# State space drive with high and low parts stacked in 128 rows

### What does this kernel compute?

```python
SSM_GROUPS, SSM_GROUP_CH, SSM_STATE = 16, 16, 64
def s5_glu(p_ssm, a_re, a_im, log_step, b_re, b_im, c_re, c_im, d_skip, w_val, w_gate):
    u = p_ssm.astype(jnp.float32).reshape(bsz, s, SSM_GROUPS, SSM_GROUP_CH)
    ...
    bu_re = jnp.einsum('bsgc,gpc->bsgp', u, bbar_re)
    bu_im = jnp.einsum('bsgc,gpc->bsgp', u, bbar_im)
    # an associative scan over time, y = Re(C x) + D u, GELU and GLU
```

### What was edited?

From step 2 on, a drive no longer takes its operands as they are. ScalarE copies the 32 input rows and their 32 rows of weights into fp32r (the high parts), VectorE subtracts these from the originals (the low parts), and the parts are put into two tiles of 128 rows, so that the four blocks of 32 rows hold high by high, low by high, high by low and low by low. One fp32r pass over all 128 rows then gives each of the two products. ScalarE makes the third and fourth block out of copies, the last two only when VectorE's low parts are there. The stacks lie in words of `mixw` whose weights are no longer used, and there is one pair of them for all steps. A semaphore `glu_act` is merged with `s_gla`, with counts to match.

```diff
+FIRST_STACK = 2
...
+        mixw_r = sb("mixw_r", [P, M_W], F32R)
...
+        ustack, wstack = mixw_r[:, 0:S], mixw_r[:, S:S + 2 * P]
+
+        def stack_rows(s):
+            g = s % 4
+            return [slice(32 * (g ^ i), 32 * (g ^ i) + 32) for i in range(4)]
+
+        def stack_weights(s):
+            return mixw[stack_rows(s)[0], W2_B + (s // 4) * 2 * P:W2_B + (s // 4 + 1) * 2 * P]
...
                 if s:
                     pe.wait_ge(s_rot, s)
+                if s >= FIRST_STACK:
+                    pe.wait_ge(stacked, 3 * (s - FIRST_STACK) + 3)
                 for im in range(2):
                     c = W2_B + ((s // 4) * 2 + im) * P
-                    last = mm(psum[:, im, :], mixw[r, c:c + P], ussm[r, s // 4, :], True, True)
+                    if s >= FIRST_STACK:
+                        last = mm(psum[:, im, :], wstack[:, im * P:im * P + P], ustack, True, True)
+                    else:
+                        last = mm(psum[:, im, :], mixw[r, c:c + P], ussm[r, s // 4, :], True, True)
                 last.then_inc(s_bu, 1)
...
+            def high_stack(s):
+                own, crossed, low_w, _ = stack_rows(s)
+                if s > FIRST_STACK:
+                    act.wait_ge(s_bu, s)
+                nc.scalar.activation(ustack[own, :], ussm[own, s // 4, :], ACT.Copy)
+                nc.scalar.activation(wstack[own, :], stack_weights(s), ACT.Copy).then_inc(stacked, 1)
+                nc.scalar.activation(ustack[low_w, :], ussm[own, s // 4, :], ACT.Copy)
+                nc.scalar.activation(wstack[crossed, :], stack_weights(s), ACT.Copy)
+
+            def copy_stack(s):
+                own, crossed, low_w, both_low = stack_rows(s)
+                act.wait_ge(stacked, 3 * (s - FIRST_STACK) + 2)
+                nc.scalar.activation(ustack[both_low, :], ustack[crossed, :].bitcast(F32), ACT.Copy)
+                nc.scalar.activation(wstack[both_low, :], wstack[low_w, :].bitcast(F32), ACT.Copy).then_inc(stacked, 1)
...
             nc.scalar.activation(gn_tok, psum[:, 3, 0:24], ACT.Sqrt, bias=cst2_eps, scale=1.0 / HD).then_inc(gn_act, 1)
+            high_stack(FIRST_STACK)
             for n in range(1, 3 * KD - 1):
                 gate(n)
                 if n + 3 < 3 * KD:
                     high_gate(n + 3)
+                if n % 3 == 1 and FIRST_STACK < (n + 5) // 3 < 8:
+                    high_stack((n + 5) // 3)
+                if n % 3 == 2 and FIRST_STACK <= (n + 4) // 3 < 8:
+                    copy_stack((n + 4) // 3)
...
+            def low_stack(s):
+                own, crossed, low_w, _ = stack_rows(s)
+                dve.wait_ge(stacked, 3 * (s - FIRST_STACK) + 1)
+                TT(ustack[crossed, :], ussm[own, s // 4, :], ustack[own, :].bitcast(F32), ALU.subtract)
+                low(wstack[low_w, :], stack_weights(s), wstack[own, :].bitcast(F32), stacked)
+
             for s in range(8):
                 rotate(s)
                 low_gate(3 * s + 2)
+                if s == 0:
+                    low_stack(FIRST_STACK)
+                elif FIRST_STACK < s + 1 < 8:
+                    low_stack(s + 1)
```

More of the change, by code:

```diff
@@ L237, in build @@
         with ExitStack() as whole:
-            h, ring, wdr, d2, hid, scr = (whole.enter_context(nc.sbuf_tensor(n, shape, F32)) for n, shape in (
+            h, ring, wdr, d2, hid, scr, mixw = (whole.enter_context(nc.sbuf_tensor(n, shape, F32)) for n, shape in (
                 ("h", [P, KD, S]),
@@ L243, in build @@
                 ("hid", [P, 24, S]),
-                ("scr", [P, 6720])))
+                ("scr", [P, 6720]),
+                ("mixw", [P, M_W])))
         h_lo = sb("h_lo", [P, KD, S], F32R)
@@ L250, in build @@
         scr_r = sb("scr_r", [P, 6720], F32R)
-        mixw = sb("mixw", [P, M_W])
+        mixw_r = sb("mixw_r", [P, M_W], F32R)
         gains = sb("gains", [P, LAYERS, G_W])
@@ L434, in build @@
         glu_mm = sem("glu_mm")
-        glu_act = sem("glu_act")
         ssm_y = sem("ssm_y")
@@ L565, in build @@
         s_cz = sem("s_cz")
+        stacked = sem("stacked")
+        ustack, wstack = mixw_r[:, 0:S], mixw_r[:, S:S + 2 * P]
[4 more added lines that the diff above has]
+            return mixw[stack_rows(s)[0], W2_B + (s // 4) * 2 * P:W2_B + (s // 4 + 1) * 2 * P]
         wgu, wd1, wd2, wmix, wsmall = t_in["wgu"], t_in["wd1"], t_in["wd2"], t_in["wmix"], t_in["wsmall"]
@@ L2015, in _ @@
                 act.wait_ge(glu_mm, 3 + m)
-                nc.scalar.activation(hid[:, 16 + m, :], psum[:, 2 + m, :], ACT.Sigmoid).then_inc(glu_act, 1)
+                nc.scalar.activation(hid[:, 16 + m, :], psum[:, 2 + m, :], ACT.Sigmoid).then_inc(s_gla, 1)
             act.wait_ge(glu_mm, 4)
@@ L2824, in _ @@
                 dve.wait_ge(glu_mm, 1 + m)
-                dve.wait_ge(glu_act, 1 + m)
+                dve.wait_ge(s_gla, 5 + m)
                 TT(yt[6 + m], psum[:, m, :], hid[:, 16 + m, :], ALU.mult).then_inc(ssm_y, 1)
```

### What does the profiler show before the change?

How to read it: one execution, slowest core, us unless ns; L and a number is a source line. 1 busy time by engine, 2 the same in 40 slices (tenths; PEclk the granted TensorE clock), 3 DMA queues, 4 the chain that set the end, 5 groups by cost and what they waited for, 6 DMA issues and landing times.

```text
span 2821.3 us, 37895 instructions
## 1 busy us (share of the span) xinstructions
PE 2785.4 (99%) x15378; PEld 2218.3 (79%) x15378; DVE 1460.8 (52%) x2044; ACT 993.0 (35%) x1477; POOL 230.6 (8%) x177
## 2 busy tenths in 40 slices
PE   9999999999999999999999999999989999999999
PEld 7888876788888888888767888887877665888887
DVE  5344555553345534345656434466756776543344
ACT  4222435442223422234445322254344212322233
POOL 0000012010000100001301000010002431100000
PEclk9999999999999999999999999999999999999999
DMA  4222221123222222222113222222201231222322
GB/s 154 96 93 93 90 102 41 57 77 108 96 93 93 101 93 93 93 97 105 53 44 118 93 93 93 96 87 75 68 25 32 79 97 50 82 93 97 105 84 90
DMA packets 55933, 241.92 MB, mean 86 GB/s; under 512 B 6456, under 2 KB 8824, under 8 KB 37008
## 3 DMA queue, kind: packets, MB, share of 16 engines
q1 hardware_dynamic: 53984, 233.38, 24.1%
q10 hardware_dynamic: 1440, 6.77, 0.6%
q0 software_dynamic: 400, 0.23, 0.1%
HBM read 238.34 MB, written 2.10 MB: 85 GB/s over the span
## 4 chain that ended last, share of the span: by engine, by line
PE 92%; DVE 5%; ACT 2%; issue 1%; POOL 0%; DMA 0%; POOLq 0%; DVEq 0%; SPq 0%; ACTq 0%; PEldq 0%
PE psum L580 91%; DVE ring_lo L2056 1%; PE psum L976 1%; DVE hid L2272 1%; ACT highs L1627 0%; POOL scr L2869 0%; DVE scr L2231 0%; DVE h_lo L2078 0%; DVE scr L2235 0%; ACT L1635 0%; DMA ring<-in_wgu 0%; PE psum L1211 0%; DVE scr L2356 0%; DVE scr L2670 0%; ACT scr L1958 0%
## 5 line engine op out<-in xcount | busy, mean ns | idle before, releaser
L580 PE MATMUL psum<-highs 128*128 128x512 f32 (+1 forms) x3536 | 1280.0, 391 | 4.2 <-DVE ring_lo L2056 2.0
L580 PE MATMUL psum<-highs,ring_lo 128*128 128x512 f32 (+1 forms) x2696 | 1032.4, 390 | 0.0
L580 PE MATMUL psum<-h_lo,highs 128*128 128x512 f32 x2192 | 853.2, 389 | 0.0
L580 PEld LDWEIGHTS psum<-highs 128*128 128x128 f32 x3536 | 663.2, 188 | 154.8 <-issue 11.4
L2056 DVE TENSOR_TENSOR ring_lo<-ring,highs 128x2048 fp32r<-128x2048 f32 (+3 forms) x173 | 364.4, 2107 | 757.6 <-ACT highs L1627 688.1
L580 PEld LDWEIGHTS psum<-highs,ring_lo 128*128 128x128 f32 (+1 forms) x2696 | 505.5, 187 | 106.6 <-issue 0.5
L580 PEld LDWEIGHTS psum<-h_lo,highs 128*128 128x128 f32 x2192 | 410.9, 187 | 84.8 <-issue 0.5
L1627 ACT ACTIVATE highs<-ring 128x2048 fp32r<-128x2048 f32 x110 | 206.5, 1877 | 559.3 <-DMA ring<-in_wgu 535.4
L2869 POOL TENSOR_TENSOR scr<-scr 128x512 f32<-128x512 f32 x45 | 70.8, 1572 | 1719.9 <-ACT scr L1573 1716.8
L580 PE MATMUL psum<-highs,wdr_lo 128*128 128x512 f32 x488 | 190.0, 389 | 0.0
L2056 DVE TENSOR_TENSOR highs<-hid,highs 128x512 fp32r<-128x512 f32 x160 | 110.5, 693 | 143.3 <-ACT highs L1640 89.7
(11 more groups left out here) (418 smaller groups left out, 2923.0 us busy)
## 6 DMA issues: line engine op xcount, KB each, us to landing
ring<-in_wgu SPq DMA_DIRECT2D x105, 1024.0 KB, 5.2
wdr<-in_wd SPq DMA_DIRECT2D x110, 256.0 KB, 2.6
ring<-in_wd SPq DMA_DIRECT2D x25, 1024.0 KB, 4.8
ring<-in_wmix SPq DMA_DIRECT2D x28, 512.0 KB, 3.6
ring<-in_wmix SPq DMA_DIRECT2D x12, 1024.0 KB, 4.9
ring<-in_wproj SPq DMA_DIRECT2D x22, 512.0 KB, 3.5
ring<-in_wmix SPq DMA_DIRECT2D x8, 768.0 KB, 4.3
ring<-in_wgu SPq DMA_DIRECT2D x10, 512.0 KB, 5.3
```

The source lines that it names most:

```text
L580: return nc.tensor.matmul(o, w, r, start=start, stop=stop, skip_group_check=True)
```

### How long did it take before?

| | before |
|---|---|
| median of 3 runs | 2822.49 us (2822.12 to 2824.66) |
| the profiled execution | 2823.11 us, span 2821.3 us |
| TensorE (PE) busy | 2785.4 us, 99% |
| VectorE (DVE) busy | 1460.8 us, 52% |
| ScalarE (ACT) busy | 993.0 us, 35% |
| GpSimd (POOL) busy | 230.6 us, 8% |
| chain that ended last | PE 92%, DVE 5%, ACT 2% |

### What was predicted before the run?

TensorE was taken as the limit in the state space stage, busy for all 20.00 of 20 us. The terms 7.6 - 0.6 - 0.8 = 6.2 us off 2822.5 gave 2816.4 us, range 2814.0 to 2819.8.

### Did it help?

The edit hardly moved the run time (-0.26%).

The changed kernel takes 2816.97 us (median of 18 runs, 2814.16 to 2822.09) against 2823.35 us before (18 runs, 2822.05 to 2829.65). The ratio is 0.9974 with an interval of 0.9968 to 0.9981: faster by 0.26%, or some 7 us. The profiled execution took 2817.85 us, span 2815.9 us.

The account below looks back on a forecast made before the run.

Parts of the forecast that it names:

- What is removed: TensorE's drives: four fp32 records (1.72 us) become two fp32r passes (0.46 us), so six drives save 6 x 1.26 = 7.6 us.
- extra changes from fp32 to fp32r: At drives 3, 5 and 7, before an fp32 readout, TensorE changes once more: about 0.2 us each, 0.6 us back.
- The wait for the stack: At drive 5, VectorE's subtractions and ScalarE's copies end after TensorE's branches: 0.8 us lost; other drives have 0.5 to 2 us slack.
- The fear that the late gate split holds VectorE: ScalarE's stack copy delays the gate split, VectorE and next drive: six steps each lose 2 us net, 2834 us; slower: 0.05.
- The sum: Whole kernel: 7.6 us saved on drives, less 0.6 and 0.8 us, gives 6.2 us off 2822.5.

### Why was the prediction right, and where its terms were off?

The prediction was 2816.4 us, faster than before by about 6.2 us; 2816.97 us was measured.

**The main cause.** The gain is TensorE's own time in a stage that TensorE bounds. Before, a drive (the product of the state space inputs with their weights, once per step) was two fp32 products with 32 rows, and TensorE needed 1.91 us from its start to the gate pass behind it; after, it is two fp32r passes over 128 rows, and 0.58 us. Over the six changed drives the stage became 7.45 us shorter (156.42 to 148.97 us in the traces). With all the stacks made but the drives left in fp32 the kernel took 2825.45 us against 2824.66 us (ratio 1.0001), and the stage was 0.72 us longer than before apart from one stretch of lower clock, so nothing else in the change gains. With the stack from step 5 on, three drives gave 4.48 us. The Trainium skill, FP8 and Floating Point Precision, section TensorE Precision Notes, describes true fp32 as four passes, high by high, high by low, low by high and low by low. The traces are near that in cost: in a row of equal products, an fp32 product of 512 columns advances TensorE by 2 x 0.43 = 0.86 us and one fp32r pass by 0.23 us, a factor of 3.7. The records of 32-row and of 128-row fp32 products start 0.43 us apart alike, so a 32-row product leaves rows empty without being shorter, and the stack puts the four terms side by side in them.

**What is removed: right in kind, too small.** The prediction took 1.26 us for a drive, four record spacings of 0.43 us less two passes of 0.23 us, and thus 7.6 us for six, less 0.6 us for extra changes from fp32 to fp32r: 7.0 us. Measured without any cost of the stack (the stack made once) the six drives gave 1.41, 1.25, 1.41, 1.49, 1.65 and 1.48 us, 8.69 us in all. For the drive of step 4 the difference comes out of the starts: two gaps of the old drive were wider than 0.43 us, the first (0.53 us) and the one from its last record to the first gate pass (0.52 us). The wider gap behind the first fp32r pass (0.34 us) stood in the gate before and stands in the drive now, and cancels. The last three drives, which come directly behind their branches, gave 0.23 to 0.24 us more than those with the small products of a norm in between; the prediction counted all alike.

**The extra changes from fp32 to fp32r: right.** 0.2 us was charged for each of the drives 3, 5 and 7, which have an fp32 readout behind them. Drive 3 gives 0.16 us less than drives 2 and 4, and drives 5 and 7 give 0.16 and 0.17 us less than drive 6.

**The wait for the stack: right in cause, too small, and at one more place.** The prediction had VectorE's two subtractions and ScalarE's two copies end after TensorE's branches at the drive of step 5, and nowhere else, with 0.8 us. Its own terms, 2284.3 + 0.69 + 0.43 + 0.60 + 0.4, make 2286.4 and not the 2286.6 us that it states, so half of the 0.8 us was allowance. The trace has 0.86 us without work there, but the drive gives 1.10 us less than with a stack that is always ready (0.39 against 1.49 us). The step that was too simple is to measure from the end of the branches: with its stack ready, the drive starts 4.75 us after the branches began, before their modelled end at 5.31 us. At step 5 it started 6.17 us after, 1.42 us later, of which 0.32 us came back because its two passes then followed each other sooner. By the same count the drive of step 7, which was said to have slack, started 0.47 us late and lost 0.14 us. The drive of step 3, also counted as having slack, had none: its last copy ended at 2236.55 us and it started at 2236.70 us, just in time. With VectorE's subtractions put ahead of its gate part both losses are gone, and the stage takes the 147.73 us that it takes when the stack is made only once.

**The fear that the late gate split holds VectorE: fell.** ScalarE does wait, up to 8.6 us, for VectorE's low parts, and the gate's high part behind it comes late: VectorE waited for it for 1.2 to 1.5 us behind the drives of steps 3 to 5, where it did not wait before. But its waits for these high parts between 2200 and 2366 us sum to 17.1 us, against 19.3 us before. Making no stacks in steps 3 to 7 gave nothing but those 1.24 us.

**The sum.** 8.69 - 1.24 = 7.45 us in the stage, where 6.2 us was forecast: 1.7 us too little for the drives, and 0.4 us too little for the wait, which went the other way. The ratio 0.9974 stands for 7.3 us, the two medians lie 6.4 us apart, and the two profiled spans 5.4 us. The difference between stage and spans arose ahead of the change: TensorE began the six long products before the first drive at 2171.90 us in the kernel before and at 2174.18 us in the changed one, and in the other four kernels between 2172.35 and 2176.48 us. At least a part of it goes with the clock: from 2080 to 2090 us the granted clock was 0.66 and 0.65 in the changed kernel and 1.00 in the kernel before. That 2816.97 us lies within 0.6 us of the forecast is partly luck: two errors of the sum went against each other, and differences of some us ahead of the stage came on top.

### What carries over to other kernels?

An fp32 product with 32 rows of contraction can be turned into one fp32r pass over 128 rows, if its high and low parts are stacked; here it was worth 1.25 to 1.65 us for a pair of 512-column products and cost six copies and two subtractions a step on engines with room. Count the gain from the start of the product to the second pass behind it, so that the changes between fp32 and fp32r are in it. Then look, for each use, at whether the last part of the stack is made some 0.5 us before TensorE is through with what stands ahead: here a drive with its stack ready started that much before the modelled end of the branches. Whether VectorE's two subtractions stood behind or ahead of its gate part decided 1.24 us.

### What was not expected of the hardware?

A stretch of lower granted clock falls into this part of every trace, but not at the same place; 1.00 is full clock, 2.4 GHz, and the lower level is half of it. In the kernel before it was in the 5 us from 2170, where six products took 4.46 us (first row: busy times and clock; second: timeline of TensorE); in the changed kernel it came later, in a stretch in which TensorE was full, and the same six products took 2.81 us. In that stretch of lower clock fp32r passes started 0.43 us apart, where they otherwise start 0.23 us apart.

```profile
2170.00:2175.00 5.00, 4.02 (x31) 2.14 (x29) 2.56 (x3) 2.41 (x4) 3.48 (x3) 0.68 0.08 30
...
2171.90 4.46 PE L580 MATMUL psum<-hid,cst 128*128 128x512 f32 x6 [0.49 <-ACT hid L1958]
```

```profile
2185.00:2190.00 5.00, 5.00 (x28) 4.38 (x28) 4.86 (x5) 4.91 (x9) 4.92 (x4) 0.75 0.46 144
2190.00:2195.00 5.00, 5.00 (x22) 4.08 (x21) 4.89 (x6) 1.68 (x2) 4.25 (x6) 0.91 0.00 0
...
2174.18 2.81 PE L593 MATMUL psum<-hid,cst 128*128 128x512 f32 x6 [0.49 <-ACT hid L1976]
```

The first of these cost 4.46 - 2.81 = 1.65 us, and the one in the readout of the kernel with unused stacks cost 3.57 - 1.91 = 1.66 us. Further ahead, the kernel before had none from 2080 to 2090 us:

```profile
2080.00:2085.00 5.00, 4.01 (x147) 3.45 (x136) 2.19 (x7) 1.15 (x3) 0.00 (x0) 1.00 0.01 3
2085.00:2090.00 5.00, 4.92 (x153) 4.22 (x149) 3.21 (x10) 2.32 (x10) 0.00 (x0) 1.00 0.01 3
```

The changed kernel had one:

```profile
2080.00:2085.00 5.00, 4.01 (x64) 3.08 (x61) 1.90 (x6) 1.26 (x3) 0.00 (x0) 0.66 0.02 3
2085.00:2090.00 5.00, 5.00 (x115) 4.32 (x113) 2.05 (x6) 0.94 (x3) 0.00 (x0) 0.65 0.00 0
```

What sets where they fall, and how many an execution has, stays open. The time of an execution goes with its mean granted clock: of 23 executions of the kernel before, the nine at 0.997 took 2822.01 to 2822.53 us and the four at 0.994 took 2827.45 to 2830.04 us. At 0.997 the changed kernel took 2814.16 to 2814.80 us (four executions), 7.2 to 8.4 us less, which fits the 7.45 us of the stage. Executions of one kernel lay up to 8 us apart, so effects of about 1 us were read from stretches of the traces and not from the times.
